# Two first key tiles taken through the rows together, x in eight pieces with the norm gain as a column, and the second key tile copied raw

**Profile.** One profiled execution on the slowest core, in us unless ns is written; L12 is line 12 of the kernel. 1 busy time (PEld: TensorE's weight loads), 2 busy tenths in 40 slices (PEclk: granted clock), 3 DMA queues, 4 the chain that ended last, 5 costly groups with the idle time before them and its releaser, 6 DMA issues.

```text
span 636.1 us, 11108 instructions; the slowest of 8 cores (632.3 to 636.1 us)
## 1 busy us (share of the span) xinstructions
PE 617.0 (97%) x3181; PEld 418.3 (66%) x3181; DVE 560.5 (88%) x823; ACT 487.7 (77%) x703; POOL 22.0 (3%) x52
## 2 busy tenths in 40 slices
PE   7899999999999999899999999999999999999987
PEld 6797889699866666556666666666666666555554
DVE  4897887978898979889999999999999998798897
ACT  6772674647489868988888888888898887778785
POOL 0000000010000000000000000000000000000010
PEclk9989999999999999999999999999999999999999
DMA  8993654976799999999999999999999999999993
GB/s 245 334 311 129 227 199 160 324 287 221 249 320 354 336 349 349 330 334 346 345 344 346 320 341 347 342 346 338 331 343 335 344 348 328 345 342 341 346 336 124
DMA packets 29333, 196.16 MB, mean 308 GB/s; under 512 B 3565, under 2 KB 3829, under 8 KB 6421
## 3 DMA queue, kind: packets, MB, share of 16 engines
q1 hardware_dynamic: 27732, 191.81, 88.4%
q10 hardware_dynamic: 1543, 3.65, 2.0%
HBM read 194.14 MB, written 1.30 MB: 307 GB/s over the span
## 4 chain that ended last, share of the span: by engine, by line
PE 75%; SPq 9%; DMA 9%; ACT 2%; DVE 2%; issue 2%; ACTq 0%; DVEq 0%
PE ps L601 36%; PE ps L605 19%; SPq L500 8%; DMA ring_o<-units 6%; PE ps L579 5%; DMA x<-x 3%; PE ps L576 3%; PE ps L586 3%; PE ps L584 2%; ACT w_hi L973 1%; PE ps L918 1%; PE ps L660 1%; PE ps L547 1%; PE ps L724 1%; DVE conv L1678 1%
## 5 line engine op out<-in xcount | busy, mean ns | idle before, releaser
L1297 DVE TENSOR_TENSOR low_ring<-ring,w_hi 128x1024 fp32r<-128x1024 f32 x144 | 170.0, 1218 | 16.4 <-ACT w_hi L973 15.8
L973 ACT ACTIVATE w_hi<-ring 128x1024 fp32r<-128x1024 f32 x144 | 145.8, 1050 | 43.9 <-PE ps L586 26.1
L601 PE MATMUL ps<-w_hi,h_hi 128*70 128x512 f32 x352 | 138.8, 394 | 0.8 <-ACT w_hi L973 0.8
L601 PE MATMUL ps<-w_hi,h_lo 128*70 128x512 f32 x352 | 138.1, 392 | 0.0
L1297 DVE TENSOR_TENSOR low_ring_e<-ring_e,w_hi 128x1024 fp32r<-128x1024 f32 x88 | 103.4, 1219 | 7.8 <-ACT w_hi L973 7.5
L973 ACT ACTIVATE w_hi<-ring_e 128x1024 fp32r<-128x1024 f32 x88 | 88.7, 1051 | 12.8 <-PE ps L605 6.9
L1297 DVE TENSOR_TENSOR low_ring_h<-ring_h,w_hi 128x1024 fp32r<-128x1024 f32 x66 | 77.5, 1218 | 5.4 <-ACT w_hi L973 5.3
L601 PEld LDWEIGHTS ps<-w_hi,h_hi 128*70 128x70 f32 x352 | 49.0, 139 | 33.4 <-issue 1.6
L601 PEld LDWEIGHTS ps<-w_hi,h_lo 128*70 128x70 f32 x352 | 49.1, 139 | 31.7
L601 PE MATMUL ps<-w_hi,gate_hi 128*70 128x512 f32 x172 | 68.8, 400 | 0.0
L973 ACT ACTIVATE w_hi<-ring_h 128x1024 fp32r<-128x1024 f32 x66 | 65.6, 1047 | 3.3 <-DMA ring_h<-units 3.3
(11 more groups left out here) (347 smaller groups left out, 1037.8 us busy)
## 6 DMA issues: line engine op xcount, KB each, us to landing
ring<-units SPq DMA_DIRECT2D x71, 1024.0 KB, 12.9
ring_e<-units SPq DMA_DIRECT2D x44, 1024.0 KB, 17.3
ring_h<-units SPq DMA_DIRECT2D x33, 1024.0 KB, 19.5
ring_x<-units SPq DMA_DIRECT2D x14, 1024.0 KB, 14.5
ring_o<-units SPq DMA_DIRECT2D x10, 1024.0 KB, 20.8
x<-x SPq DMA_DIRECT2D x3, 1032.0 KB, 13.9
ring<-units SPq DMA_DIRECT2D x4, 512.0 KB, 24.8
ring_m<-units SPq DMA_DIRECT2D x2, 1024.0 KB, 9.8
```

The lines of the kernel that those rows point to most:

```text
L601: pe.matmul(to, tokens(k, part), upper[:, i * cols:(i + 1) * cols], start=(start and part == 0), stop=False, skip_group_check=True)
L973: nc.scalar.activation(split_at(n, half)[0], raw(n)[:, half * HALF:(half + 1) * HALF], ACT.Copy).then_inc(s("w_hi"), 1)
L1297: tt(lower, raw(n)[:, half * HALF:(half + 1) * HALF], upper.bitcast(F32), SUB).then_inc(s("w_lo"), 1)
```

**Starting point.**

| | us |
|---|---|
| four timed runs | 638.12, 641.14, 637.68, 711.16 |
| median | 639.63 |
| the profiled execution | 637.62 |
| its span, core 7, the slowest | 636.1 |
| spans of the 8 cores | 632.3 to 636.1 |
| PE busy | 617.0 (97%) |
| DVE busy | 560.5 (88%) |
| ACT busy | 487.7 (77%) |

**Task.**

```python
h = rmsnorm(x, norm1)                       # x * rsqrt(mean(x*x) + 1e-6) * norm1
z = h @ w_in                                # 2048 -> 3848 columns, split among three mixers
au, av, bq, bk, bv, cq, ck, cv, co, ci, cf = jnp.split(z, IN_OFFSETS, axis=-1)
a_out, _ = chunk_mlp(gelu(au), gelu(av), a_v_gain, a_spatial_w, a_spatial_b)
q, k = per-head rmsnorm(bq), rmsnorm(bk);  b_out = windowed attention(q, k, bv, bias, sinks)
ch = mlstm(cq, ck, cv, ci + bias_i, cf + bias_f, C0, n0, m0)
c_out = rmsnorm(ch, c_h_gain) * sigmoid(co)
x = x + concat([a_out, b_out, c_out]) @ w_out
u = rmsnorm(x, norm2) @ w_up                # 2048 -> 2 x 5632
g, a = split(conv_b + sum(shifted(u, j) * conv_w[j] for j in range(3)))
x = x + (silu(g) * a) @ w_down              # 5632 -> 2048
```

**Modification.** The norm gain is no table of its own any more but the last column of every row of x (column 515, which no token uses), and eps is a memset. x comes in eight pieces, and their place among the weight parts differs. PE takes each row for both tiles, the upper parts of four rows first, then the lower parts. ACT and DVE do the squares and their sums in other places, most of them behind the last rows. ACT copies the finished sums of the second key tile raw, so that its bank is free without the norm factor; VectorE scales the copy. The norm, the gates and the sum of the gates' parts, and their steps on ACT and DVE, move to later units; the turned rows come between the halves of unit 10.

```diff
-SCALE, SCALE_N = packed([("g1", KC), ("eps", 1)])
-X_PIECES = [(0, 2), (2, 4), (4, 8), (8, 12), (12, 16)]
+X_PIECES = [(0, 1), (1, 2), (2, 4), (4, 6), (6, 8), (8, 12), (12, 14), (14, 16)]
+GAIN = XW - 1
...
+    raw_1 = Region(r_z.at, r_z.end - r_z.at).take("raw_1", [P, S0 + 2 * NS])
...
-    EARLY_DONE, SIDE_DONE, GATES_DONE, OWN_DONE = done(IN_UNITS.index(("cv", 3))), half_no(22, 0), half_no(3, 0) + 1, half_no(U_OUT, 0)
+    EARLY_DONE, SIDE_DONE, GATES_DONE, OWN_DONE = done(IN_UNITS.index(("cv", 3))), half_no(22, 0), done(3), half_no(U_OUT, 0)
...
-    PE_STEPS = {(2, 0): ["norm"], (2, 1): ["gates"], (5, 1): ["rs_turn", "k_norm"], (10, 0): ["rows_out"],
+    PE_STEPS = {(2, 1): ["norm"], (3, 0): ["gates"], (4, 1): ["gate_sum"], (6, 1): ["rs_turn", "k_norm"], (10, 0): ["rows_out"],
...
-    ACT_STEPS = {(5, 0): ["norm"], (5, 1): ["gates"], (6, 1): ["k_square"], (8, 0): ["gates_log", "k_root"], (9, 0): ["gates_exp"],
+    PE_BETWEEN = {(10, 0): ["rows_turn"]}
+    ACT_STEPS = {(3, 1): ["raw_ck1"], (5, 1): ["norm"], (6, 0): ["gates"], (6, 1): ["k_square"], (8, 0): ["gates_log", "k_root"], (9, 0): ["gates_exp"],
...
-    DVE_STEPS = {(5, 0): ["norm", "read_ck0", "read_ck1", "read_cv0"], (6, 0): ["read_bk0", "gates"], (7, 1): ["rs_tok"],
+    DVE_STEPS = {(5, 1): ["norm", "read_ck0"], (6, 0): ["read_ck1", "read_cv0"], (6, 1): ["read_bk0", "gates"], (7, 1): ["rs_tok"],
...
         load_x(0)
         load_part(0, 0, COLS)
+        load_part(1, 0, COLS)
         load_x(1)
-        load_part(1, 0, COLS)
         load_x(2)
         load_part(0, COLS, HALF)
         load_part(1, COLS, HALF)
         load_x(3)
+        load_x(4)
         load_part(0, HALF, UNIT)
         load_part(1, HALF, UNIT)
-        load_x(4)
+        load_x(5)
+        load_x(6)
+        load_x(7)
+        load(2)
         sp.dma_start(first[:], io["first"]).then_inc(s("first_in"), 16)
-        for u in range(2, U_OUT + 8):
+        for u in range(3, U_OUT + 8):
...
             for q in range(4):
                 half = q // 2
-                for u in range(2):
-                    upper, lower = split_at(u, half)
-                    part = 2 * min(q, 2) + u + 1
-                    pe.wait_ge(s("first_hi"), part)
-                    for k in range(4 * q, 4 * q + 4):
-                        w = upper[:, (k - half * KC // 2) * P:(k - half * KC // 2 + 1) * P]
-                        if u == 0:
-                            pe.wait_ge(s("h_lo"), k + 1)
+                part = 2 * min(q, 2) + 1
+                for k in range(4 * q, 4 * q + 4):
+                    at = slice((k - half * KC // 2) * P, (k - half * KC // 2 + 1) * P)
+                    pe.wait_ge(s("h_lo"), k + 1)
+                    for u in range(2):
+                        if k == 4 * q:
+                            pe.wait_ge(s("first_hi"), part + u)
+                        w = split_at(u, half)[0][:, at]
                         for i in range(2):
                             pe.matmul(ps[:, bank(u), 0:S0], w, h_early[:, k, i, :], start=(k == 0 and i == 0), stop=False,
                                       skip_group_check=True)
                         pe.matmul(side_out(u)[:, 0:2 * NS], w, h_side[:, k, :, :], start=(k == 0), stop=False, skip_group_check=True)
-                    pe.wait_ge(s("first_lo"), part)
-                    for k in range(4 * q, 4 * q + 4):
-                        w = lower[:, (k - half * KC // 2) * P:(k - half * KC // 2 + 1) * P]
+                for k in range(4 * q, 4 * q + 4):
+                    at = slice((k - half * KC // 2) * P, (k - half * KC // 2 + 1) * P)
+                    for u in range(2):
+                        if k == 4 * q:
+                            pe.wait_ge(s("first_lo"), part + u)
+                        w = split_at(u, half)[1][:, at]
                         pe.matmul(ps[:, bank(u), 0:S0], w, h_early[:, k, 0, :], start=False, stop=(k == KC - 1), skip_group_check=True)
                         mm = pe.matmul(side_out(u)[:, 0:NS], w, h_side[:, k, 0, :], start=False, stop=(k == KC - 1),
                                        skip_group_check=True)
-                    if q % 2:
-                        mm.then_inc(s("half_used"), 1)
+                        if k % (KC // 2) == KC // 2 - 1:
+                            mm.then_inc(s("half_used"), 1)
 
         def tile(u):
 
             before = TILE_BEFORE.get(IN_UNITS[u])
-            if before:
+            if before == ("ck", 1):
+                pe.wait_ge(s("raw_read"), 1)
+            elif before:
...
+                for name in PE_BETWEEN.get((u, half), ()):
+                    step(name)
...
+            if name == "gate_sum":
                 pe.wait_ge(s("gates_copied"), 1)
...
+            if name == "rows_out":
...
         def h_upper(piece):
             act.wait_ge(s(f"x_in{piece}"), 16)
             for k in range(*X_PIECES[piece]):
-                if k == 1:
-                    hi_first(0, 0)
-                g1 = const("g1")[:, k:k + 1]
+                g1 = x[:, k, GAIN:XW]
                 nc.scalar.activation(h_early[:, k, 0, :], x[:, k, 0:S0], ACT.Copy, scale=g1)
                 nc.scalar.activation(h_side[:, k, 0, :], x[:, k, S0:XW], ACT.Copy, scale=g1).then_inc(s("h_hi"), 1)
 
-        act.wait_ge(s("zero_made"), 1)
-        nc.scalar.activation(small[:, 1:2], small[:, 0:1], ACT.Copy)
-        act.wait_ge(s("scale_in"), 16)
+        act.wait_ge(s("zeros"), 1)
+        nc.scalar.activation(small[:, 0:1], eps[0:NT, :], ACT.Copy)
+        def squares(q):
+            if q == 3:
+
+                act.wait_ge(s("sq_pair"), 1)
+            nc.scalar.activation(squares_at(q), x[:, 4 * q:4 * q + 4, :], ACT.Square).then_inc(s("sq_made"), 1)
+
         h_upper(0)
+        hi_first(0, 0)
+        hi_first(1, 0)
         h_upper(1)
-        hi_first(1, 0)
-        squares(0)
         h_upper(2)
-        act.dma_start(w_gate[:], io["w_gate"]).then_inc(s("w_gate_in"), 16)
-        act.dma_start(rows[:], io["rows"]).then_inc(s("rows_in"), 16)
         hi_first(0, 1)
         hi_first(1, 1)
+        squares(0)
         h_upper(3)
+        h_upper(4)
+        act.dma_start(w_gate[:], io["w_gate"]).then_inc(s("gates_in"), 16)
+        act.dma_start(rows[:], io["rows"]).then_inc(s("gates_in"), 16)
         hi_first(0, 2)
         hi_first(1, 2)
+        h_upper(5)
+        h_upper(6)
+        h_upper(7)
         squares(1)
-        h_upper(4)
         hi_half(2, 0)
+        act.wait_ge(s("half_used"), 1)
+        hi_half(2, 1)
         squares(2)
         squares(3)
-        act.wait_ge(s("half_used"), 1)
-        hi_half(2, 1)
...
+            if name == "raw_ck1":
+                act.wait_ge(s("half_used"), done(1))
+                nc.scalar.activation(raw_1[:, 0:S0], ps[:, bank(1), 0:S0], ACT.Copy)
+                nc.scalar.activation(raw_1[:, S0:S0 + 2 * NS], side_out(1)[:, 0:2 * NS], ACT.Copy).then_inc(s("raw_read"), 1)
...
-                g1 = const("g1")[:, k:k + 1]
+                g1 = x[:, k, GAIN:XW]
                 stt(out=h_early[:, k, 1, :], in0=x[:, k, 0:S0], scalar=g1, in1=h_early[:, k, 0, :].bitcast(F32), op0=MULT, op1=SUB)
                 stt(out=h_side[:, k, 1, :], in0=x[:, k, S0:XW], scalar=g1, in1=h_side[:, k, 0, :].bitcast(F32), op0=MULT, op1=SUB)\
                     .then_inc(s("h_lo"), 1)
 
-        total = sq[:, 0, 0:2, :]
-        nc.vector.memset(small[:, 0:1], 0.0).then_inc(s("zero_made"), 1)
-        nc.vector.memset(hi_places[WARM][:, 0:COLS].bitcast(F32), 0.0).then_inc(s("zero_made"), 1)
-        dve.wait_ge(s("scale_in"), 16)
+        nc.vector.memset(eps, EPS).then_inc(s("zeros"), 1)
+        nc.vector.memset(hi_places[WARM][:, 0:COLS].bitcast(F32), 0.0).then_inc(s("zeros"), 1)
         h_lower(0)
+        h_lower(1)
         lo_first(0, 0)
-        h_lower(1)
         lo_first(1, 0)
         h_lower(2)
+        h_lower(3)
         lo_first(0, 1)
         lo_first(1, 1)
-        sum_squares(0)
-        h_lower(3)
+        h_lower(4)
+        h_lower(5)
         lo_first(0, 2)
         lo_first(1, 2)
+        h_lower(6)
+        h_lower(7)
+        total = sq[:, 0, 0:2, :]
+        sum_squares(0)
         sum_squares(1)
         tt(total, total, sq[:, 1, 0:2, :], ADD).then_inc(s("sq_pair"), 1)
-        h_lower(4)
         lo_half(2, 0)
         sum_squares(2)
+        lo_half(2, 1)
         sum_squares(3)
         dve.wait_ge(s("sq_pair"), 1)
         link(tt(sq_2[:, 0:2, :], sq_2[:, 0:2, :], sq[:, 1, 0:2, :], ADD))
         link(tt(total, total, sq_2[:, 0:2, :], ADD))
         tt(sq[:, 0, 0, :], sq[:, 0, 0, :], sq[:, 0, 1, :], ADD).then_inc(s("sq_total"), 1)
-        lo_half(2, 1)
-
-
-        dve.wait_ge(s("w_gate_in"), 16)
-        tt(w_gate[:], w_gate[:], const("g1").unsqueeze(2).broadcast_to([P, KC, GATE_W]), MULT).then_inc(s("w_gate_scaled"), 1)
+
+        dve.wait_ge(s("gates_in"), 32)
+        tt(w_gate[:], w_gate[:], x[:, :, GAIN:XW].broadcast_to([P, KC, GATE_W]), MULT).then_inc(s("w_gate_scaled"), 1)
...
```

(82 more changed lines are left out.)

**Outcome.** Run time went up by 1.8%.

The kernel after takes 664.24 us in the median of 7 timed runs (648.28 to 666.21), the kernel before 639.49 us (10 runs, 637.61 to 711.16). The ratio of the comparable runs is 1.0179, 95% interval 1.0132 to 1.0227, so the change costs some 11 us.

The account below looks back on a forecast made before the run. The prediction took TensorE's waits for x rows and splits in the first 60 us as the bound, with TensorE and DMA full later. Terms +0.2 and -0.87 us, stated sum -0.6, from near 638.5 us: predicted 638.3 us, range 634.5 to 642.

Parts of the forecast that it names:

- The change acts in the first 60 us: Start of the kernel, where TensorE waits for x rows and splits; later TensorE and DMA are both full.
- what TensorE loses reaches the end nearly in full: TensorE's early losses or gains reach the kernel's end nearly in full, since loads are issued when it frees buffers.
- The end of the first two tiles: First two tiles, ending at 39.06 us before; forecast to end at about 39.3 us, +0.2 us.
- The 24.5 us: Forecast landing time of rows 8 to 11 of x, where tile 1's second half landed before; usable at 26.2 us.
- The 5 us of idle time ahead of them: TensorE idles some 5 us ahead of the last eight rows; clock at 0.74 of full, 1.3 us lost.
- The gate step's wait of 0.87 us removed: At the gate step, splitting it was to remove TensorE's wait of 0.87 us.
- the forecast -0.6 us: Whole kernel: the forecast's stated sum of its terms, a small gain.
- The clock: TensorE's clock ahead of the last eight rows: falls as before, 0.74 of full over 5 us, 1.3 us lost.
- The raw copy of the second key tile: Lets the norm come later and costs ScalarE about 1 us where it has slack.
- The 643 us for a clock that stays low: Slow case: lower clock for all eight rows gives 643 us; slower by over 0.5% was given 0.11.
- 11.7 us of work: Eight rows of the first two tiles on TensorE at full clock, 4 x 2.93 us, ending at 37.9 us.

**Why the prediction was wrong.**

The forecast was 638.3 us, no change, with a range of 634.5 to 642 us. The measured ratio is 1.0179, interval 1.0132 to 1.0227, some 11 us longer.

**The main cause, which the forecast did not have.** The weights come in units of 1 MB; ScalarE makes the upper part of each half unit and VectorE the lower part (a split), and TensorE multiplies with them. The change moves two small steps of TensorE, the turning of the norm row and the sum of the key squares, from behind unit 5 to behind unit 6, a wide tile of 12 us. VectorE's copy of the turned norm, 0.15 us long, then starts at 78.81 us instead of 68.33 us (core 0), after 9.63 us of idling, and a split, about 8 us of gate rows and the next splits stand behind it. TensorE runs out of split weights at 84 us and waits 7.47 us in one piece (7.5 us on every core), and then works at half clock for some microseconds, which costs 2.3 us more. With these two steps put back behind unit 5, and all else as changed, the kernel is as fast as before (ratio 1.0003, interval 0.9981 to 1.0025); with only these two steps moved in the kernel before, it is slower by 1.3% (ratio 1.0134, interval 1.0094 to 1.0175). With VectorE's copy taken behind that split and the gate rows in the changed kernel, the wait of 7.47 us shrinks to 0.61 us, and the ratio to 1.0037.

**The step that failed: "The change acts in the first 60 us".** The table of TensorE's steps in the diff has, beside the entries for the norm and the gates, one for "rs_turn" and "k_norm", the two steps above. The forecast has no term for it, which puts it at nothing without a reason. The steps hold TensorE for only 0.3 us (78.44 to 78.74 us). What mattered was who waits for them: two engines that split weights for TensorE, each of which does its work in the order of its queue. VectorE's gate rows were ready at 70 us, and it did nothing until 78.81 us. The Trainium skill states this of these queues ("PSUM — Partial Sum Buffer", section "Engine vs sequencer instructions"): "ScalarE/VectorE/GpSimdE queues are strict FIFO." The trace agrees, by those 9.63 us.

**That what TensorE loses reaches the end nearly in full.** This held. Unit 10 starts 10.5 us later on core 0, and the span is 9.7 us longer: the DMA queue stood still in the wait (2 GB/s from 85 to 90 us), and from 200 to 600 us both TensorE and DMA are close to full, so little is made up.

**The end of the first two tiles, forecast 0.2 us later.** It came 0.56 us earlier in the mean of the cores (37.02 instead of 37.58 us). Off in detail, small in effect. Rows 8 to 11 of x were forecast to land at 24.5 us and to be usable at 26.2 us; ScalarE starts them at 22.08 to 23.14 us on all eight cores, and TensorE at 25.03 us on core 0. The 24.5 us was read on core 7 of the kernel before, the slowest; on core 4 the same load had landed by 23.08 us. The last eight rows then took 12.3 us on core 0, 0.6 more than forecast. The 5 us of idle time ahead of them did not come in one piece: on core 0 the waits were 0.71, 1.11, 0.39, 0.56 and 1.04 us, and the clock stayed at 1.00 in every window up to 80 us.

**The gate step's wait of 0.87 us removed.** It went, but another came: at the start of unit 4 TensorE waits 1.4 us on seven cores and 0.8 us on core 7. The norm comes later now, and with it VectorE's read of the second key tile, which ends at 59.75 us on core 0 instead of 55.23; unit 4 waits for this read. Unit 4 does start 1.05 us earlier in the mean (59.61 instead of 60.66 us), but the sum of the gates' parts, 1.0 us of TensorE, now lies behind that point. At unit 7, where both kernels have done the same work, the gain is 0.03 us (78.34 instead of 78.37 us). So of the forecast -0.6 us nothing is left there.

**The clock.** It was forecast to fall ahead of rows 8 to 11, as it had before. The reading behind this, 0.74 from 30 to 35 us, was of core 7; the other seven cores of the kernel before show 1.00 there, and in the kernel after all eight do. On core 0 it fell in the wait of 7.47 us, stood at 0.50 in the window from 90 to 95 us, that is at 1.2 GHz, and was back at 1.00 from 100 us on. The Trainium skill has these two levels ("TensorE: Matmul & The Clock Gate", part 1, "What's actually happening"), with the lower one after idle time; the trace agrees.

**The raw copy of the second key tile.** ScalarE does it at 40.35 us, in 0.8 us, and idles 4.80 us soon after, so it cost nothing that shows, as forecast. But it frees the bank only for unit 3. Unit 4 still waits for VectorE's scaled read, and letting the norm come later made that read late, which the forecast did not weigh: with the two steps put back, unit 4 waits 2.21 us on core 7 for this read, and the clock falls to 0.50 behind it.

**The sums.** 0.2 us lost and 0.87 us won, on 638.5 us, give 637.8 us and not 638.3. The 643 us for a clock that stays low does not come out either: 11.7 us of work at 0.74 of the clock from 26.2 us on would give about 640.6 us, at half clock about 648 us. Neither bears on the outcome.

**What to carry to other kernels.**

In a table of steps per engine, cost a moved step by what its waiters hold up, and not by its own length: list the engines that wait for it, and what stands behind that wait in their queues. A small step that others need goes ahead of a long block, even if the engine has to wait a little for it; here some 0.7 us saved by unit 7 was paid with some 10. Where it cannot go earlier, put ready work ahead of the waiting instruction in the other engine's queue; that took 7.47 us of waiting down to 0.61 us. Where two operations end together, as ScalarE's split and VectorE's read of the second key tile did at 59.75 us, look in the kernel for what the waiting engine asks for; the profile named the split, and it was the read.

**What the runs showed of the hardware.**

After a wait of 7.47 us TensorE worked at half clock until between 95 and 100 us (0.84 in that window). Waits of 0.4 to 1.1 us, five of them between 10 and 25 us, left the clock at 1.00 on core 0. On core 7 a wait of 2.67 us and one of 0.81 us were followed by a pair of matmuls of 0.87 instead of 0.53 us. In the changed kernel with the two steps put back, waits of 1.4 to 1.7 us at unit 4 left the clock at 1.00 on six cores, and waits of 1.85 and 2.21 us on the other two were followed by 0.58 and 0.50 from 62.5 to 65 us. Idling of 9.4 us on ScalarE and 9.6 us on VectorE did not show in TensorE at once: it was fully busy from 60 to 80 us on split weights that were ahead, and stopped only at 84 us. A low busy share of the engines that feed it, in a window where TensorE is full, was the early sign.
